# First projection chunks computed for all five token blocks, with the first chunk split and the block roots separate

**Trace summary.** One profiled execution on the slowest core, in us unless ns is written; L12 is line 12 of the kernel. 1 busy time (PEld: TensorE's weight loads), 2 busy tenths in 40 slices (PEclk: granted clock), 3 DMA queues, 4 the chain that ended last, 5 costly groups with the idle time before them and its releaser, 6 DMA issues.

```text
span 661.8 us, 11049 instructions
## 1 busy us (share of the span) xinstructions
PE 637.2 (96%) x3570; PEld 524.5 (79%) x3570; DVE 509.4 (77%) x750; ACT 403.0 (61%) x628; POOL 116.0 (18%) x183
## 2 busy tenths in 40 slices
PE   3999999999999999999999999999999999999993
PEld 0577767889999999888787888888888888888872
DVE  2667566757575766776679899898989999899995
ACT  5552113345555564763347498888888888888873
POOL 2042000166000000100014700000000000280341
PEclk9999999999999999999999999999999999999998
DMA  9975777549211135496398999999999999999776
GB/s 328 386 260 181 267 251 247 168 125 352 64 49 56 57 105 155 133 329 209 128 313 299 381 416 418 420 420 420 420 420 420 420 420 418 412 404 377 299 266 158
DMA packets 77275, 188.18 MB, mean 284 GB/s; under 512 B 7959, under 2 KB 29516, under 8 KB 77236
## 3 DMA queue, kind: packets, MB, share of 16 engines
q1 hardware_dynamic: 65120, 152.07, 61.9%
q0 software_dynamic: 7520, 22.49, 10.0%
q10 hardware_dynamic: 4598, 13.15, 4.9%
HBM read 166.13 MB, written 21.54 MB: 284 GB/s over the span
## 4 chain that ended last, share of the span: by engine, by line
PE 85%; DVE 5%; DMA 3%; SPq 2%; ACT 2%; issue 1%; POOL 1%; ACTq 0%; POOLq 0%; DVEq 0%
PE ps L2183 23%; PE ps L2203 12%; PE ps L1894 10%; PE ps L1918 8%; PE ps L1950 7%; PE ps L1922 5%; PE ps L1994 3%; PE ps L1971 3%; PE ps L1827 2%; PE ps L1985 2%; PE ps L2159 2%; SPq L471 2%; PE ps L1792 1%; PE ps L2220 1%; DMA qkv_mem<-in_w_mod 1%
## 5 line engine op out<-in xcount | busy, mean ns | idle before, releaser
L2183 PE MATMUL ps<-split_ring,split_rows 128*128 128x512 f32 x714 | 167.2, 392 | 0.4 <-DVE split_rows L1612 0.2
L1529 DVE TENSOR_TENSOR split_ring<-qkv_mem,split_ring 128x1024 fp32r<-128x1024 f32 x123 | 142.9, 1224 | 21.5 <-ACT split_ring L993 21.5
L2183 PEld LDWEIGHTS ps<-split_ring,split_rows 128*128 128x128 f32 x714 | 132.7, 188 | 28.8 <-DVE split_ring L1529 0.8
L993 ACT CAST split_ring<-qkv_mem 128x1024 fp32r<-128x1024 f32 x123 | 120.1, 1052 | 9.3 <-ACT catT_mem L1098 9.3
L1918 PE MATMUL ps<-split_rows,split_ring 128*128 128x384 f32 x288 | 87.1, 349 | 0.0
L2203 PE MATMUL ps<-split_ring,split_rows 128*128 128x512 f32 x360 | 86.4, 395 | 0.0
L2203 PEld LDWEIGHTS ps<-split_ring,split_rows 128*128 128x128 f32 x360 | 66.6, 188 | 13.7
L1922 PE MATMUL ps<-split_rows,split_ring 128*128 128x256 f32 x288 | 77.0, 280 | 0.0
L1529 DVE TENSOR_TENSOR split_ring<-raw_ring,split_ring 128x1024 fp32r<-128x1024 f32 x64 | 74.3, 1222 | 0.0
L1894 PE MATMUL ps<-split_ring,split_rows 128*128 128x512 f32 x288 | 68.0, 393 | 0.0
L993 ACT CAST split_ring<-raw_ring 128x1024 fp32r<-128x1024 f32 x64 | 62.4, 1047 | 1.1 <-DMA raw_ring<-in_w_exp_up 1.1
(11 more groups left out here) (372 smaller groups left out, 896.0 us busy)
## 6 DMA issues: line engine op xcount, KB each, us to landing
qkv_mem<-in_w_exp_gate SPq DMA_DIRECT2D x64, 512.0 KB, 8.3
qkv_mem<-in_w_exp_up SPq DMA_DIRECT2D x60, 512.0 KB, 7.1
raw_ring<-in_w_exp_down SPq DMA_DIRECT2D x60, 512.0 KB, 8.1
raw_ring<-in_w_mod SPq DMA_DIRECT2D x26, 512.0 KB, 4.6
qkv_mem<-in_w_mod SPq DMA_DIRECT2D x32, 256.0 KB, 7.1
expert_rows<-catT_mem ACTq DMA_DIRECT2D x14, 512.0 KB, 6.5
expert_rows<-work POOLq DMA_DIRECT2D x26, 256.0 KB, 5.9
raw_ring<-in_w_in SPq DMA_DIRECT2D x12, 512.0 KB, 6.3
```

What stands on the lines that cost most here:

```text
L993: nc.scalar.copy(moe_split(tile, j, r, 0), moe_raw(tile, j, r)).then_inc(S["hi"], 1)
L1529: tt(moe_split(tile, j, r, 1), moe_raw(tile, j, r), moe_split(tile, j, r, 0).bitcast(F32), ALU.subtract).then_inc(S["lo"], 1)
L2183: ins = mm(ps[:, j, :], rows[:, s, k * P:(k + 1) * P], moe_split(tile, j, k // 2, m)[:, (k % 2) * N:(k % 2 + 1) * N], start=(k == 0 and s ...
```

**Starting point.**

| | us |
|---|---|
| three runs: median (lowest to highest) | 663.06 (662.72 to 665.06) |
| span of the profiled execution | 661.8 |
| TensorE busy | 637.2 |
| VectorE, ScalarE, GpSimd busy | 509.4, 403.0, 116.0 |
| first panel's matmuls begin, end | 11.73, 16.79 |
| first chunk's projection begins | 23.48 |
| z_rows(3) begins | 49.28 |

**Task.**

```python
m = silu(cond) @ w_mod + b_mod            # (2, 6*1024): one row for latent, one for context tokens
h = rmsnorm(x, g_pre1) * (1 + scale1) + shift1
z = h @ w_in                              # 1024 -> [q | k | v | B | C | u], 512 columns each
q, k = rope(q), rope(k)                   # latent tokens only
lam = exp(sum(lambda_q1 * lambda_k1)) - exp(sum(lambda_q2 * lambda_k2)) + lam_init
# then attention and a gated convolution, w_o, gated residual, a routed expert layer, gated residual
```

**Modification.**

`z_first` now takes all five blocks, in five banks, and `z_rows` begins with k. The first chunk's weights and rows are made and used in two parts, and it stands ahead of the second panel. Roots are taken for blocks 0 and 1 together, then for each block by itself, with its scaling behind it. The panels keep to one PSUM bank, the row transposes behind the first two to one other. All of the second weight chunk (k) is split within the first stage; pairs, row quarters and rotations move to later steps. g_pre1 now comes with the conditioning rows; the other small constants come later, and the two lambda matmuls stand behind the v projection's fourth block.

```diff
-        GROUP_AT = {g: g - 3 for g in range(3, 3 + KC)}
-        ROWS = {5: ((8, 0),), 7: ((8, 1),), 9: ((8, 2),), 10: ((8, 3),), 11: ((9, 0),), 12: ((9, 1), (9, 2)), 13: ((9, 3),)}
-        SPLITS = {2: quarters("in", 1, 0, 1), 3: quarters("in", 1, 1, 3), 4: quarters("in", 1, 3, 4)}
+        GROUP_AT = {g: g - TB for g in range(TB, TB + KC)}
+        ROWS = {6: ((8, 0),), 8: ((8, 1),), 9: ((8, 2),), 10: ((8, 3),), 11: ((9, 0),), 12: ((9, 1), (9, 2)), 13: ((9, 3),)}
+        SPLITS = {TB - 1: quarters("in", 1)}
...
-        for g in range(2, 3 * TB):
+        for g in range(TB - 1, 3 * TB):
...
+        EARLY_Q = 4 * MOD_EARLY
+        MOD_BANK = 4
+        H_BANK = (0, 5, 0, 0, 0, 0, 0, 0)
+        TURN_BANK = (4, 1)
+        ROOT_ENDS = {1: 0, 2: 2, 3: 3, 4: 4}
+        FIRST_BANKS = (3, 6, 7, 2, 5)
+
+        def z_bank(g):
+            return FIRST_BANKS[g] if g < TB else (0, 6, 7, 2, 5)[g % TB]
...
-        GROUP_BANK, ROWS_BANK = 2, 4
+        GROUP_BANK, ROWS_BANK = 3, 4
...
+            act.dma_start(crow[2 * KC:3 * KC, :], a["g_pre1"].rearrange("l (k p) -> (l k) p", p=P)).then_inc(S["cond_in"], 16)
...
-            nc.scalar.activation(rt, ssq, ACT.Sqrt, bias=epsc, scale=1.0 / D).then_inc(S["rms1"], 1)
+                if b in ROOT_ENDS:
+                    done = slice(ROOT_ENDS[b], b + 1)
+                    nc.scalar.activation(rt[:, done], ssq[:, done], ACT.Sqrt, bias=epsc, scale=1.0 / D).then_inc(S["rms1"], 1)
...
+            def split_hi_first(half):
+                cols = slice(half * N, (half + 1) * N)
+                if half == 0:
+                    act.wait_ge(rawl[0], raw_value[0])
+                nc.scalar.copy(spl[:, 0, 0, cols], raw[:, 0, cols]).then_inc(S["hi" if half else "first_act"], 1)
+
+            def h_chunk_first():
+                act.wait_ge(S["a1_ready"], 1)
+                act.wait_ge(S["h_tr"], 1)
+                for half in range(2):
+                    cols = slice(half * 2 * P, (half + 1) * 2 * P)
+                    ins = nc.scalar.activation(hf_rows(0)[:, cols], ps[:, H_BANK[0], cols], ACT.Identity,
+                                               bias=B1[:, 0, 0:1], scale=A1[:, 0, 0:1])
+                    if half == 0:
+                        link(ins)
+                        nc.scalar.copy(hS[:, 0, 0, cols], hf_rows(0)[:, cols]).then_inc(S["first_act"], 1)
+                    else:
+                        ins.then_inc(S["hf_lat"], 1)
+                        act.wait_ge(S["hf_lat"], 1)
+                        act.wait_ge(S["hf_ctx"], 1)
+                        nc.scalar.copy(hS[:, 0, 0, 2 * P:TOK], hf_rows(0)[:, 2 * P:TOK]).then_inc(S["hT_lat"], 1)
...
-            for r in range(4):
-                split_hi(("in", 0, r))
-                h_chunk(2 * r)
-                h_chunk(2 * r + 1)
+            split_hi_first(0)
+            split_hi_first(1)
+            h_chunk_first()
+            h_chunk(1)
+            split_hi(("in", 0, 1))
+            h_chunk(2)
+            h_chunk(3)
+            split_hi(("in", 0, 2))
...
+            def first_norm(b, o, n):
+                cols = slice(o, o + n)
+                ts(x[:, b, cols], x[:, b, cols], rstd[:, b:b + 1], None, ALU.mult).then_inc(S["xn_ready"], 1)
+
+            def first_rstd(b):
+                done = slice(ROOT_ENDS[b], b + 1)
+                dve.wait_ge(S["rms1"], list(ROOT_ENDS).index(b) + 1)
+                link(nc.vector.reciprocal(rstd[:, done], rt[:, done]))
+            first_rstd(1)
+            first_norm(0, 0, D)
+            first_norm(1, 0, D)
+            first_rstd(2)
+            first_norm(2, 0, D)
+            first_rstd(3)
+            first_norm(3, 0, D)
+            first_rstd(CTX)
+            first_norm(CTX, 0, D)
...
+            def split_lo_first(half):
+                cols = slice(half * N, (half + 1) * N)
+                dve.wait_ge(*((S["hi"], 1) if half else (S["first_act"], 2)))
+                tt(spl[:, 0, 1, cols], raw[:, 0, cols], spl[:, 0, 0, cols].bitcast(F32), ALU.subtract
+                   ).then_inc(S["lo" if half else "first_dve"], 1)
+
+            def h_lo_first(half):
+                cols = slice(0, 2 * P) if half == 0 else slice(2 * P, TOK)
+                dve.wait_ge(*((S["hT_lat"], 1) if half else (S["first_act"], 3)))
+                tt(hS[:, 1, 0, cols], hf_rows(0)[:, cols], hS[:, 0, 0, cols].bitcast(F32), ALU.subtract
+                   ).then_inc(S["hT_ctx" if half else "first_dve"], 1)
             mod_rows_out(0)
-            split_lo(("in", 0, 0))
+            split_lo_first(0)
             mod_columns(0)
             h_ctx(0)
+            split_lo_first(1)
+            h_lo_first(0)
             h_ctx(1)
-            h_lo(0)
-            dve.wait_ge(S["lam_mm"], 1)
-            nc.vector.tensor_copy(lamw[:, 0:1], ps[:, 6, 0:1]).then_inc(S["lam_cp"], 1)
-            nc.vector.tensor_copy(lamw[:, 1:2], ps[:, 3, 0:1]).then_inc(S["lam_cp"], 1)
-            for n in range(1, MOD_EARLY):
-                mod_rows_out(n)
-                h_lo(2 * n - 1)
-                split_lo(("in", 0, n))
-                mod_columns(n)
-                h_ctx(2 * n)
-                h_lo(2 * n)
-                h_ctx(2 * n + 1)
-            h_lo(KC - 1)
-            split_lo(SPLITS[2][0])
+            h_lo_first(1)
+            h_lo(1)
+            mod_rows_out(1)
+            mod_columns(1)
+            h_ctx(2)
+            split_lo(("in", 0, 1))
+            h_lo(2)
+            h_ctx(3)
+            h_lo(3)
+            mod_rows_out(2)
+            mod_columns(2)
...
+            for g in range(TB, 3 * TB):
+                if g <= TB + 2:
+                    rope_rows(2 * (g - TB))
+                    rope_rows(2 * (g - TB) + 1)
+                elif g <= TB + 6:
+                    rope_rows(g - 2)
...
+                if n >= 1 and quarters[0] == 0:
+                    pe.wait_ge(S["a1_ready"], n)
...
-            def z_first(k):
+            def z_first(k, blocks=range(TB)):
                 n = place["in", 0]
-                pe.wait_ge(S["hT_ctx"], k + 1)
-                part_ready(n, k)
-                for g, bank in enumerate((3, 6, 7)):
+                if k == 0 and blocks[0] == 0:
+                    pe.wait_ge(S["first_dve"], 2)
+                else:
+                    pe.wait_ge(S["hT_ctx"], k + 1)
+                    part_ready(n, k)
+                for g in blocks:
                     for s, m in PASSES:
-                        ins = mm(ps[:, bank, :], hS[:, s, k, g * P:(g + 1) * P], weight(n, k, m),
+                        ins = mm(ps[:, FIRST_BANKS[g], :], hS[:, s, k, g * P:(g + 1) * P], weight(n, k, m),
                                  start=(k == 0 and s + m == 0), stop=(k == KC - 1 and s == 1))
                     if k == KC - 1:
                         ins.then_inc(S["z_mm"], 1)
...
             pe.wait_ge(S["cols_ready"], 2)
-            mod_early(0)
+            mod_early(0, range(2))
+            h_transposes(0)
+            mod_early(0, range(2, 3))
             ctx_transposes(0)
-            h_transposes(0)
+            mod_early(0, range(3, 4))
             h_transposes(1)
             mod_cols(0)
-            pe.wait_ge(S["lam_prod"], 1)
-            mm(ps[:, 6, 0:1], ones[0:DQ, :], lamp[0:DQ, :], start=True, stop=True)
-            mm(ps[:, 3, 0:1], ones[DQ:P, :], lamp[DQ:P, :], start=True, stop=True).then_inc(S["lam_mm"], 1)
+            z_first(0, range(2))
+            z_first(0, range(2, 4))
+            pe.wait_ge(S["hf_lat"], 2)
+            z_first(0, range(4, TB))
             mod_early(1)
-            pe.wait_ge(S["lam_cp"], 2)
-            z_first(0)
+            z_first(1, range(1))
             mod_cols(1)
             h_transposes(2)
+            z_first(1, range(1, TB))
+            z_first(2, range(1))
             h_transposes(3)
-            z_first(1)
             mod_early(2)
-            z_first(2)
+            z_first(2, range(1, 2))
             mod_cols(2)
+            z_first(2, range(2, TB))
             ctx_transposes(1)
+            z_first(3, range(1))
             h_transposes(4)
+            mod_early(3)
+            z_first(3, range(1, 2))
+            mod_cols(3)
+            z_first(3, range(2, TB))
+            z_first(4, range(1))
             h_transposes(5)
-            z_first(3)
-            mod_early(3)
-            z_first(4)
-            mod_cols(3)
+            z_first(4, range(1, TB))
+            z_first(5, range(1))
             h_transposes(6)
+            z_first(5, range(1, TB))
+            z_first(6, range(1))
             h_transposes(7)
-            z_first(5)
-            z_first(6)
+            z_first(6, range(1, TB))
+            pe.wait_ge(S["stage_in"], 16 * 6)
+            pe.wait_ge(S["a1_ready"], MOD_EARLY)
+            nc.tensor.transpose(ps[:, MOD_BANK, 0:15], vrow, ident[0:15, 0:15]).then_inc(S["rows_tr"], 1)
             z_first(7)
...
+                elif g == TB + 8:
+                    pe.wait_ge(S["qkT"], 2 * TB + 1)
```

(117 more changed lines are left out.)

74 lines of the change are left out of this document (36 added, 38 removed).

**Effect.** The edit cost 0.81% of the run time.

| | before | changed |
|---|---|---|
| median, lowest to highest (us) | 663.66, 662.72 to 666.06 | 668.94, 668.20 to 671.21 |
| ratio, 95% interval | | 1.0081, 1.0063 to 1.0099 |
| span of the profiled execution (us) | 661.8 | 667.1 |
| first chunk's projection begins | 23.48 | 23.32 |
| projection of all eight chunks done for five blocks | (60.46, worked out below) | 65.45 |

The whole loss, 5.77 us, is there when the convolution begins; the stages behind it take 0.5 us less than before.

A forecast was written before the change was run, and what follows sets the result against it. TensorE was taken to bound the kernel from 23.5 us, so only idle time ahead of the first projection could be won: 663.06 - 1.0 us won + 0.4 us given back, about 662.4 us, range 659.8 to 666.0.

The forecast's parts named there:

- TensorE bounds the stage, and only idle time ahead of it can be won: From 23.5 us TensorE bounds, its work not made less; about 2 us idle ahead of the first projection.
- these 1.9 us: Second modulation panel's time on TensorE, added to the first chunk's 3.5 us: both done at 26.2 us.
- The bias add would start 0.4 us earlier, near 16.8 us: Before the first chunk: normalisation begins before the last square, so the add starts when the panel's last weights land.
- The parts would save 1.2 us more: Ahead of the first chunk: halved pieces on ScalarE and VectorE save about 1.2 us.
- 20.8 us: Estimated start of the first chunk's projection, after the earlier bias add and the halved pieces.
- Fifteen matmuls would take 3.5 us: First chunk's projection on TensorE: fifteen matmuls at 0.23 us each take 3.5 us.
- 0.4 us would be given back: On TensorE: lambda matmuls moved into the bound stretch and waits from shared PSUM banks cost together about 0.4 us.
- The two causes named: Lambda matmuls moved from idle time; shared PSUM banks making TensorE wait for VectorE; together about 0.4 us.
- The way to the other side: Weights packed two block steps later into the four-slot ring land late, stalling TensorE: 667 us; slower was given 0.17.
- a gain of 0.6 us: Whole kernel: 1.0 us won by the mark at 26.2 us, less 0.4 us given back.

The follow-up runs named there:

- both orders put back: Against the changed kernel: first panel's matmuls in one piece and second panel ahead of the first chunk's projection; 665.76 us, ratio 1.0032 to the kernel before.

**Why the prediction was wrong.**

The main cause: the order of TensorE's work at the start, together with the lower clock level that TensorE has there. The change puts the first chunk's projection ahead of the second modulation panel, but also puts transposes between the quarters of the first panel, so that this panel ends at 19.43 us in place of 16.79 us and the first chunk starts at 23.32 us, only 0.16 us before the 23.48 us of the kernel before. The second panel, which used to fill the wait, now costs 1.92 us behind the chunk; and the clock at its lower level makes the chunk 1.6 us longer. With the first panel put back in one piece the kernel took 665.45 us, and with the second panel put back ahead of the chunk 665.41 us, in place of 668.94 us: either gives back about 3.5 of the 5.3 us (3.2 us by the ratios to the kernel before), of which some 1.6 us in each is the clock, which stayed up in both profiles. The kernel before took 663.4 to 663.5 us beside them.

- **TensorE bounds the stage, and only idle time ahead of it can be won.** The first half held: the engine is busy 20.99 of the 21.50 us from 23.5 us. But its busy time was taken as fixed, and it grew by 3.2 us over the whole kernel, with the same 3,570 matmuls. The second panel, moved out of the idle time, costs 1.92 us behind the chunk; the forecast had these 1.9 us in its sum, but as paid for by an earlier start.
- **The bias add would start 0.4 us earlier, near 16.8 us.** This is the step that failed. The scaling did end earlier, at 14.98 us in place of 17.24 us. The add starts at 19.55 us, because it waits for the first panel, 4.57 us. I took the panel's end from the trace of before and did not lay out the new order on TensorE: the transposes of the latent blocks' first feature chunk and of the context block, 1.12 and 0.66 us, stand ahead of the panel's third and fourth quarters. With the panel in one piece the add started at 16.93 us, as forecast. But it also started at 17.34 and 17.46 us in two kernels that left the order and kept TensorE busy ahead of the panel with thirty-two transposes of the identity. So the pieces hold the add to 19.55 us only together with the slow start of TensorE, which the lengths of like rows put down to the lower clock level: 1.12 us in place of 0.66 us for four transposes.
- **The parts would save 1.2 us more.** Right, and somewhat better: from the bias add to the first matmul it is 23.32 - 19.55 = 3.77 us, before 22.45 - 17.16 = 5.29 us to the point at which the first chunk's rows were ready. With the panel in one piece the chunk started at 21.08 us, where 20.8 us was forecast; its weights came 0.77 us earlier in that execution.
- **Fifteen matmuls would take 3.5 us.** This failed too. They took 5.32 us, at a granted clock of 0.50 from 25 to 27 us. With twenty transposes of the identity put into the wait ahead they took 3.74 us, so the clock is the cause, and not the parts in which the rows come. I had not asked what a wait ahead of the chunk does to the clock.
- **0.4 us would be given back.** From the end of the first chunk and second panel to the end of the stage the changed kernel loses 1.8 us, and to the start of the convolution 0.8 us more: 2.6 us. The two causes named, waits for VectorE before a panel's column transposes and the lambda matmuls, are there, at about 0.8 and 0.3 us. A third was put at nothing: the matmuls moved from whole-block passes into the chunk-by-chunk stage were taken to cost the same. With both orders put back they took 0.257 us each there, in place of 0.236 us, about 1.0 us for the 48. The remaining 0.5 us were not taken apart, and no run shows why a matmul is dearer in that stage.
- **The way to the other side.** I gave 667 us to weights that land late in the four-slot ring. The time is near it, the mechanism is not: in the changed kernel each of the eight modulation groups takes 1.06 or 1.07 us, so none waited. Such a wait did appear, of 0.9 to 1.1 us, in three of the six experiments.

Put beside the forecast mark by mark: the first chunk started 2.5 us later than forecast, its matmuls took 1.8 us longer, the panel behind it took the 1.9 us that it was given, and 2.6 us were given back in place of 0.4 us, less 0.5 us regained behind the convolution. That is 6.0 us, and turns a gain of 0.6 us into a loss of 5.4 us by the marks; 5.3 us were measured.

**What to carry to other kernels.**

Before work is moved behind a step that is to come sooner, write the new order of the bound engine down in full and follow the chain to that step through it; what stood in a wait there was free, and is not once it is moved. Work moved from one stage to another is to be priced at the stage that it comes to: here 0.257 us a matmul in place of 0.236 us. Small pieces put between the parts of a long step delay that whole step, here by 1.8 us (7.25 us from the panel's first to last matmul, 5.40 us in one piece), and the more so at a low clock (4.5 us with the same pieces, where TensorE had been kept busy ahead). And a gain that ends in a new wait ahead of the matmuls has to be checked against the granted clock behind it.

**What the runs showed of the hardware.**

The granted clock fell to 0.50 behind a wait of 2.37 us in the changed kernel and behind one of 2.38 us with TensorE kept busy earlier on, and stayed at 1.00 behind one of 2.37 us with the first panel in one piece, and wherever the wait was filled or was under 1 us. In the two kernels where it fell, it did so with the chunk already begun behind the wait, and it rose again while TensorE was busy without a pause, at 27.6 and 25.4 us. So a wait of this length can bring the lower level and need not; what decides it was not settled. Nor is it the same in every execution: of five runs of the kernel kept busy only ahead of the first panel, four had a mean granted clock of 0.992 to 0.994 and took 667.4 to 668.0 us, and the fifth had 0.996 and took 665.87 us. The Trainium skill, "TensorE: Matmul & The Clock Gate", section "HAM oscillation — how this bites in real kernels", tells of a loop in which each wait for data, longer there than here, sends the next matmuls to the lower clock; two of these traces agree with it, at 5.30 and 5.32 us for a chunk that takes 3.70 to 3.74 us otherwise, and the one with the first panel in one piece does not.

At the very start the clock column reads 1.00, but the durations don't. The timeline of the changed kernel, in narrow windows, shows two instructions of one shape at 12.18 and at 18.38 us:

```profile
12.18 1.06 PE L1863 MATMUL ps<-qkv_mem,cond_columns 128*32 128x512 f32 x2 [5.94 <-DMA qkv_mem<-in_w_mod]
...
18.38 0.62 PE L1863 MATMUL ps<-qkv_mem,cond_columns 128*32 128x512 f32 x2
```

Four like transposes take 1.12 us at 15.26 us and 0.66 us at 19.36 us, and 0.66 us already at 14.01 us with TensorE kept busy ahead. So in these traces the column can't be relied on for the stretch in which the engine begins; the length of like rows shows the level better.

A panel's sixteen instructions take 1.92 us together. With TensorE kept busy ahead of it, the first eight take 1.06 us and each quarter behind them, four instructions, 1.05 us: cut as in the change into a half and two quarters, with other work between, the panel takes 3.16 us of TensorE, 1.2 us more. The Trainium skill, "TensorE: Matmul & The Clock Gate", section "Part 3: Packing small matmuls — row/col tiling", says that matmuls in different parts of the array run at the same time; these rows agree, since a panel's instructions are given four different groups of 32 output partitions in turn, and a quarter, which holds only two of them, takes as long as the half, which holds all four.
